# Eight more expert slots ahead of the tail, six of them in the second half's query stage, and the far keys' logits on ScalarE

**Profile.** The page is one execution under the profiler, slowest core; times in us unless marked ns, Lnnn a source line. Parts: engine busy times, 40 slices in busy tenths (PEclk is TensorE's granted clock), DMA queues, the critical chain, the costliest instruction groups (busy, mean ns, idle before and its releaser), DMA issues.

```text
span 2532.6 us, 26006 instructions
## 1 busy us (share of the span) xinstructions
PE 2078.4 (82%) x8796; PEld 1567.8 (62%) x8796; DVE 1757.6 (69%) x3703; ACT 672.9 (27%) x1569; POOL 779.6 (31%) x539
## 2 busy tenths in 40 slices
PE   9999999999999999999999989997554545454454
PEld 7887788887878788777888868885111212121121
DVE  6751240002438789787787978677999999999987
ACT  2104212103442321771320235632111111111110
POOL 0000000000001244454443322135745556455551
PEclk9999999999999999999999999998767777777777
DMA  7764454443446699999999987488999999999996
GB/s 275 280 251 137 152 201 151 156 156 118 117 158 259 264 391 401 361 380 377 421 421 421 407 319 271 183 343 330 421 421 413 422 421 421 421 422 422 422 421 270
DMA packets 115924, 797.81 MB, mean 315 GB/s; under 512 B 14384, under 2 KB 17584, under 8 KB 20432
## 3 DMA queue, kind: packets, MB, share of 16 engines
q0 software_dynamic: 74448, 539.53, 52.2%
q1 hardware_dynamic: 41344, 256.62, 27.5%
HBM read 790.80 MB, written 5.29 MB: 314 GB/s over the span
## 4 chain that ended last, share of the span: by engine, by line
PE 55%; DVE 22%; DMA 12%; issue 7%; POOL 2%; ACT 2%; DVEq 0%; SPq 0%; POOLq 0%; ACTq 0%
PE PS L678 41%; DMA uv<-in_expert_uv,experts 8%; DVE uv L1714 5%; PE PS L675 4%; DMA reg<-in_expert_uv,experts 4%; DVE acc L1743 3%; DVE reg L1714 2%; PE PS L633 2%; DVE ring L1714 2%; POOL uv L606 1%; DMA uv<-x_tokens 1%; PE PS L839 1%; PE PS L843 1%; DVE reg L1655 1%; PE PS L829 1%
## 5 line engine op out<-in xcount | busy, mean ns | idle before, releaser
L678 PE MATMUL PS<-reg,ring 128*128 128x256 f32 x5984 | 1338.7, 383 | 30.5 <-ACT reg L1221 6.8
L678 PEld LDWEIGHTS PS<-reg,ring 128*128 128x128 f32 x5984 | 1134.6, 192 | 201.8 <-issue 44.4
L606 POOL DMA_INDIRECT uv<-in_expert_uv,experts x342 | 547.6, 1601 | 1593.5 <-DVE experts L1696 790.9
L633 PE MATMUL PS<-uv,spare 128*128 128x512 f32 x292 | 192.8, 818 | 236.8 <-ACT spare L1151 236.8
L1743 DVE SCALAR_TENSOR_TENSOR acc<-uv,coef,acc 128x1024 f32<-128x1024 f32 x265 | 340.5, 1285 | 9.4
L633 PEld LDWEIGHTS PS<-uv,spare 128*128 128x128 f32 x292 | 72.5, 263 | 358.4 <-issue 358.4
L1714 DVE CUSTOM_DVE_ANT_0 uv<-uv,h_tok 128x1024 f32<-128x1024 f32 x229 | 271.0, 1219 | 24.8 <-DMA uv<-in_expert_uv,experts 24.8
L1162 ACT ACTIVATE acts<-dots 128x2 f32<-128x2 f32 (+2 forms) x185 | 37.6, 203 | 746.8 <-DVE dots L1714 746.7
L633 PE MATMUL PS<-ring,spare 128*128 128x512 f32 x152 | 111.9, 900 | 90.6 <-ACT spare L1151 90.6
L2037 DVE TENSOR_TENSOR reg<-PS,reg 128x256 f32<-128x256 f32 x16 | 6.7, 422 | 204.8 <-PE PS L678 204.8
L1714 DVE CUSTOM_DVE_ANT_0 uv<-uv,reg 128x1024 f32<-128x1024 f32 x113 | 133.2, 1220 | 13.8 <-DMA uv<-in_expert_uv,experts 13.5
(11 more groups left out here) (294 smaller groups left out, 2038.3 us busy)
## 6 DMA issues: line engine op xcount, KB each, us to landing
ring<-in_weights SPq DMA_DIRECT2D x227, 1024.0 KB, 6.0
uv<-in_expert_uv,experts POOLq DMA_INDIRECT x342, 15.5
kv_half<-reg SPq DMA_DIRECT2D x1, 2052.0 KB, 11.0
reg<-kv_half SPq DMA_DIRECT2D x1, 2052.0 KB, 16.6
reg<-in_x_t SPq DMA_DIRECT2D x2, 1024.0 KB, 6.2
reg<-in_sub_t SPq DMA_DIRECT2D x2, 1024.0 KB, 4.8
reg<-in_expert_uv,experts POOLq DMA_INDIRECT x95, 24.9
toep<-rel_neg SPq DMA_DIRECT2D x11, 128.0 KB, 9.2
```

The costliest lines, as they stand in the source:

```text
L606: gp.indirect_dma_start(UV[r], None, a["expert_uv_2"], bass.IndirectOffsetOnAxis(ap=experts[:, e % 256:e % 256 + 1], axis=0))\
L633: mm = pe.matmul(PS[:, 6 + j, :], diag[:, n % 4, :], UV[BUF[s]][:, D + 512 * j:D + 512 * j + 512], start=begins, stop=ends, **LAX)
L678: mm = pe.matmul(out_tile(n, t), w[:, t * P:(t + 1) * P], mv, start=first and k == order[0], stop=last and k == order[-1])
```

**Timings so far.**

| | before |
|---|---|
| median of 3 runs | 2536.72 us (2535.89 to 2537.2) |
| the profiled execution's own time | 2534.45 us |
| its span in the trace | 2532.6 us |
| TensorE matmul busy | 2078.4 us (82%) |
| VectorE busy | 1757.6 us (69%) |
| ScalarE busy | 672.9 us (27%) |
| GpSimd busy | 779.6 us (31%) |
| HBM read | 790.80 MB |
| expert slots before the tail / in the tail | 206 / 306 |

**Reference program.**

```python
def stick_breaking(q, k, v):
    ...
        z = jnp.einsum('bhtd,bhsd->bhts', q[:, :, t0:t1], k[:, :, :t1]).astype(jnp.float32) * scale
        visible = jnp.arange(t1)[None, :] < jnp.arange(t0, t1)[:, None]
        log_keep = jnp.where(visible, jax.nn.log_sigmoid(-z), 0.0)
        log_between = lax.cumsum(log_keep, axis=3, reverse=True) - log_keep
        w = jnp.where(visible, jnp.exp(jax.nn.log_sigmoid(z) + log_between), 0.0)
...
def peer(h, w_q, sub_keys, expert_u, expert_v):
    ...
        u = jnp.take(expert_u, ib, axis=0)
        act = jax.nn.gelu(jnp.einsum('td,tkd->tk', xb, u).astype(jnp.float32), approximate=False)
        vv = jnp.take(expert_v, ib, axis=0)
        return jnp.einsum('tk,tkd->td', (gb * act).astype(h.dtype), vv)
```

**Modification.**

- The groups of four now reach to slot 192 (before 188), and 214 slots (before 206) come ahead of the tail.
- The last block of `OM` in the second half has two steps behind it instead of one; the query stage has three more (`MORE_QUERY`).
- In the second half's mixed heads the 512 columns of the far keys (those of the first half) are no longer scaled and masked on VectorE: ScalarE copies the stick-breaking logits out of PSUM with their scale (`far_logits`), and its exponent takes the mLSTM columns straight from PSUM with a bias. VectorE keeps the 384 near columns.
- Some semaphores are merged (left out here).

```diff
@@ -116,7 +116,7 @@
 
 
 NS = 4 * NSLOT
-FOUR = ((152, 188),)
+FOUR = ((152, 192),)
 IN_FOURS = set(itertools.chain(*(range(a, b) for a, b in FOUR)))
 GROUPS = [(s, s + (4 if s in IN_FOURS else 2)) for s in range(0, 2 * NSLOT, 2) if s not in IN_FOURS or s % 4 == 0] + [(s, s + 4) for s in range(2 * NSLOT, NS - 4, 4)] \
     + [(NS - 4, NS - 2), (NS - 2, NS - 1), (NS - 1, NS)]
@@ -125,7 +125,7 @@
 GROUP_OF = [g for g, (s0, s1) in enumerate(GROUPS) for _ in range(s0, s1)]
 
 
-FIRST_PE = 206
+FIRST_PE = 214
 
 
 def on_pe(s):
@@ -143,7 +143,7 @@
     if _g - 1 in END_GROUP:
         if END_GROUP.index(_g - 1) < 2:
             ENTRIES.append(-1 - END_GROUP.index(_g - 1))
-NUV0, NUV1, WIDE = 7, 16, 212
+NUV0, NUV1, WIDE = 7, 16, 220
 CHANGE = ENTRIES.index(WIDE)
 BUF, TIMES, BEFORE = {}, {}, {}
 _fills, _held = [0] * NUV1, [None] * NUV1
@@ -157,9 +157,11 @@
 
 NO_STEP = ((BG, 1), (BG, 3), (WO, 3), (DN, 11), (DN, 13), (DN, 14), (DN, 15), (WO2, 3))
 MORE = (2, 6, 10, 14, 18)
-TICKS = [int(hf == 1 and (kind, i) not in NO_STEP) for hf, kind, i in SEQ]
+MORE_MIXED = ()
+MORE_QUERY = (2, 6, 10)
+TICKS = [int(hf == 1 and (kind, i) not in NO_STEP) + (1 if (hf, kind, i) == (1, OM, 1) else 0) for hf, kind, i in SEQ]
 _ends = list(itertools.accumulate(1 + apart for apart in APART))
-STEPS = _ends.index(sum(TICKS) + 4 + len(MORE)) + 1
+STEPS = _ends.index(sum(TICKS) + 4 + len(MORE) + len(MORE_MIXED) + len(MORE_QUERY)) + 1
 assert GROUPS[STEPS][0] <= FIRST_PE and STEPS < GROUP_OF[15 * TOPK]
 
 
@@ -396,6 +397,7 @@
             "gate_mm", "gate_act", "gate_row", "b_xpose", "b_copy", "ones_col"))
         neg_done, z_mm, z_in, sb_ln, sb_sp, r_mm, sb_arg, sb_exp, y_mm, y2_copy = (sem(n) for n in (
             "neg_done", "z_mm", "z_in", "sb_ln", "sb_sp", "r_mm", "sb_arg", "sb_exp", "y_mm", "y2_copy"))
+        ml_far, z_far = sem("ml_far"), sem("z_far")
         ml_qk, ml_bc, ml_arg, ml_exp, ml_p, ml_mm, ml_abs, ml_max, ml_rec, ml_y, ml_sq = (sem(n) for n in (
             "ml_qk", "ml_bc", "ml_arg", "ml_exp", "ml_p", "ml_mm", "ml_abs", "ml_max", "ml_rec", "ml_y", "ml_sq"))
         y2_sum, y2_log, y2_root, y2_norm, y2_xpose, mix_sb = (sem(n) for n in (
@@ -820,6 +822,8 @@
                     o = HD2 * (c % 2)
                     if c:
                         pe.wait_ge(z_in, base + c)
+                        if hf:
+                            pe.wait_ge(z_far, c)
                     if c >= 3 and c % 2:
                         pe.wait_ge(ml_p, mb + c // 2)
                     for kt in range(nkt):
@@ -873,6 +877,8 @@
 
                 def ml_scores(e):
                     pe.wait_ge(z_in, base + min(2 * e + 3, NH2))
+                    if hf:
+                        pe.wait_ge(z_far, min(2 * e + 3, NH2))
                     if e:
                         pe.wait_ge(ml_p, mb + e)
                     else:
@@ -946,14 +952,16 @@
                     if c % 2 == 0:
                         ml_scores(c // 2)
                     else:
-                        pe.wait_ge(ml_arg, 8 * hf + nkt * (c // 2 + 1))
+                        pe.wait_ge(ml_arg, 8 * hf + 2 * (c // 2 + 1))
+                        if hf:
+                            pe.wait_ge(ml_far, 2 * (c // 2 + 1))
                     next(fill)
                     if c == NH2 - 1:
                         ml_values(NML - 1)
                     values(c)
                     if c % 2 and c < NH2 - 1:
                         ml_values(c // 2)
-                    if hf and c % 2 == 0:
+                    if hf and (c % 2 == 0 or c in MORE_MIXED):
                         next(experts_pe)
                 assert next(fill, None) is None
 
@@ -1113,6 +1121,8 @@
                         if t == 0:
                             for _ in range(TICKS[n - 1]):
                                 next(experts_pe)
+                        if hf and m - 2 in MORE_QUERY:
+                            next(experts_pe)
                 side_scores(15)
                 pe.wait_ge(sc_done, 16 * (hf + 1))
                 for g in range(8 if hf else 4):
@@ -1450,11 +1460,21 @@
                 base, mb, nkt = NH2 * hf, NML * hf, 2 * hf + 2
                 ready_for_soft()
 
+                def far_logits(c):
+                    act.wait_ge(z_mm, base + c + 1)
+                    if c >= 2:
+                        act.wait_ge(sb_exp, base + c - 1)
+                    act.activation(zb[c % 2][:, 0:2 * T], PSF[:, 0:2 * T], ACT.Copy, scale=HD2 ** -0.5).then_inc(z_far, 1)
+
                 def soft(c):
                     a_ = ab[c % 3]
+                    if hf:
+                        far_logits(c)
                     act.wait_ge(z_in, base + c + 1)
                     if base + c >= 3:
                         act.wait_ge(y_mm, base + c - 2 if c >= 3 else base)
+                    if hf:
+                        act.wait_ge(z_far, c + 1)
                     act.activation(a_, zb[c % 2], ACT.Abs).then_inc(sb_ln, 1)
                     act.wait_ge(sb_ln, 3 * (base + c) + 1)
                     act.activation(a_, a_, ACT.Exp, scale=-1.0).then_inc(sb_ln, 1)
@@ -1468,8 +1488,13 @@
                         .then_inc(evac_sem(n, t), 1)
 
                 def ml_exps(e):
-                    act.wait_ge(ml_arg, 8 * hf + nkt * (e + 1))
-                    act.activation(wts[:, 0:ncausal(hf)], wts[:, 0:ncausal(hf)], ACT.Exp).then_inc(ml_exp, 1)
+                    act.wait_ge(ml_arg, 8 * hf + 2 * (e + 1))
+                    if hf:
+                        for kt in range(2):
+                            act.activation(wts[:, T * kt:T * kt + T], PS[:, 7, 0:T], ACT.Exp, bias=b_cols[:, kt, e:e + 1])\
+                                .then_inc(ml_far, 1)
+                    near = slice(2 * T * hf, ncausal(hf))
+                    act.activation(wts[:, near], wts[:, near], ACT.Exp).then_inc(ml_exp, 1)
 
                 def pair_copy(pair):
 
@@ -1561,6 +1586,8 @@
                     elif hf:
                         owe(1)
                     settle()
+                    if hf and c in MORE_MIXED:
+                        owe(1)
                     if c == NH2 - 2:
                         for j in range(3):
                             evac_wait(act, NO[hf, OM, j // 2], j % 2)
@@ -2147,7 +2176,9 @@
                     dve.wait_ge(z_mm, base + c + 1)
                     if c >= 2:
                         dve.wait_ge(sb_exp, base + c - 1)
-                    dve.scalar_tensor_tensor(zb[c % 2], PSF[:, 0:ncol], HD2 ** -0.5, neg, ALU.mult, ALU.add).then_inc(z_in, 1)
+                    near = slice(2 * T * hf, ncol)
+                    dve.scalar_tensor_tensor(zb[c % 2][:, near], PSF[:, near], HD2 ** -0.5, neg[:, near], ALU.mult, ALU.add)\
+                        .then_inc(z_in, 1)
 
                 def softplus(c):
                     dve.wait_ge(sb_ln, 3 * (base + c) + 3)
@@ -2159,11 +2190,10 @@
                         dve.wait_ge(ml_mm, mb + e)
                     else:
                         dve.wait_ge(b_copy, 2 * hf + 1)
-                    for kt in range(nkt):
+                    for kt in range(2 * hf, nkt):
                         at_, qs = causal(hf, kt)
-                        mask = neg[:, at_] if kt < 2 * hf else after[:, 0:at_.stop - at_.start]
-                        dve.scalar_tensor_tensor(wts[:, at_], PS[:, 7, qs], b_cols[:, kt, e:e + 1], mask,
-                                                 ALU.add, ALU.add).then_inc(ml_arg, 1)
+                        dve.scalar_tensor_tensor(wts[:, at_], PS[:, 7, qs], b_cols[:, kt, e:e + 1],
+                                                 after[:, 0:at_.stop - at_.start], ALU.add, ALU.add).then_inc(ml_arg, 1)
 
                 def ml_product(e):
                     dve.wait_ge(ml_exp, mb + e + 1)
@@ -2229,6 +2259,8 @@
                         ml_scaled(c // 2 - 2)
                     if c % 2 and c < NH2 - 1:
                         tick(hf, VM if c < 4 else OM, c // 2 % 2)
+                        if hf and c in MORE_MIXED:
+                            next(experts_dve)
                     if c % 2 == 0:
                         if hf:
                             next(experts_dve)
@@ -2269,6 +2301,8 @@
                             top_list(0, 16 * tt + m, TT * m + tt)
                     if m % 2 == 0:
                         tick(hf, PQ, m // 2)
+                    if hf and m - 1 in MORE_QUERY:
+                        next(experts_dve)
                     if (hf, m) == (0, 5):
                         dve.wait_ge(top_done, 5 * 4)
                         routing(0)
```

More of the change, by code:

```diff
@@ L385, in build @@
         corner = sem("corner")
-        rel_loaded, rel_turned, rel_stored, q_turned = (sem(n) for n in (
-            "rel_loaded", "rel_turned", "rel_stored", "q_turned"))
+        rel_loaded, turned, rel_stored = (sem(n) for n in ("rel_loaded", "turned", "rel_stored"))
         s_mm, s_max, s_exp, s_rinv, s_norm, p_xpose, p_copy, pv_mm, y_done = (sem(n) for n in (
@@ L411, in build @@
```

(18 more changed lines are left out.)

**Predicted.** The prediction took DMA to bound the tail and TensorE the second half's dense stages. Its terms, -19.9 + 11 + 1 + 0.2 = -7.7 us, gave 2529 us, range 2518 to 2538.

**After the run.** The kernel needs nearly the same time, 0.16% more.

The changed kernel takes 2540.5 us (median, 2537.42 to 2544.0) against 2536.57 us: the ratio is 1.0016, with a 95% interval of 1.0009 to 1.0022. The change makes the kernel slower, by some 4 us.

A forecast was written before the change was run, and what follows sets the result against it.

The forecast's parts named there:

- TensorE's clock: Start of the query stage: TensorE leaves the output projection's gap at a lower clock, adding 1 us.
- the second step behind OM: Output projection: VectorE's extra sums, dot groups and routing delay the last residual sum; norm and query stage start 11 us later.
- The routing's part: Output projection: routing of the group ending at slot 192 comes ahead of the last residual sum, 5.6 us of VectorE.
- Both fit into what is idle there: Query stage: three steps of about 5.2 us of VectorE each and 6.3 MB of gathers fit into idle time.
- The rival named for the other side: Query stage: eleven steps outrun gathers beside weights, TensorE loses 1 us per block, 8 us more; 2537 us; slower 0.11.
- The tail: DMA-bound tail: eight slots of 1.05 MB leave it, 2.49 us each at 422 GB/s, making it 19.9 us shorter.
- The far logits: Second half's mixed heads: TensorE runs through, so moving far logits from VectorE to ScalarE gains a microsecond at most.

**Why the prediction was wrong.**

A gain of 7.7 us was forecast, and a loss of 3.9 us was measured, outside the range of 2518 to 2538 us. The sum was -19.9 us for the tail, +11 for the output projection, +1 for TensorE's clock, and 0.2 us that it gives no source for; nothing was set down for the three steps in the query stage. Two of its steps failed, both on VectorE's line of work.

- **The main cause of the loss: the second step behind OM, with its three sums, two dot groups and routing ahead of the last residual sum.** The mechanism was seen, but the term was mis-sized: 11 us were forecast (its addends give 10.3), and the output projection with its norm grew from 29.05 to 45.73 us, by 16.7. With this step, the longer groups of four that come with it and the far logits, and no step added in the query stage, the kernel took 2546.74 us against 2536.2; without the step and the longer groups, with all the rest, 2529.09. What the sum left out are, by the traces, the gathers: steps that follow without a pause need the buffer that the step before has only just freed. One such gather took 13.41 us to land beside the query weights, at 423 GB/s, and VectorE waited 1.36 and 3.75 us for the last two slots of a group of four. Where these waits were 1.5 us shorter, with no step added in the query stage, the output projection was 1.5 us shorter too. No run took the waits away. The routing's part was sized rightly: 5.6 us by its rows, and with it moved one group later the output projection was 5.6 us shorter and the kernel took 2535.09 us against 2540.5.
- **"Both fit into what is idle there": the three added steps in the query stage and their gathers were held to cost nothing, as VectorE had idle time.** This step failed too: the stage grew from 71.19 to 80.02 us. The stretch that it was read from, with VectorE busy for 11.58 of 20 us, was the least busy one; over the whole stage before, VectorE was busy for 47.65 us, so 23.5 were idle, and three steps of 5.36 us do fit into that by their sum. The larger part of the growth is a thing that the sum didn't have: with more slots ahead of the tail, the routing that goes with slot 208 falls near the end of the stage, 5.6 us of VectorE between two steps. With no second step behind OM and six slots more ahead of the tail, the stage took 80.78 us with that routing in it, and 73.39 us (the kernel 2523.3 us) with it put into the tail; so the three steps alone cost 2.2 us. From 1711.91 us on VectorE ran step behind step, 5.36 us each, and ScalarE waited up to 5.81 us for dot products, with the query copies that TensorE needed behind them. And 11.34 us of the idle time in the changed kernel stand at the stage's start, ahead of the first Gelu on ScalarE, where no step of this schedule can run; a routing item put there lengthened the stage by 1 us only.
- **The rival named for the other side**, that the query steps outrun their gathers and cost 8 us, had the place right and the cause wrong: ScalarE did wait in front of the query copies, but for VectorE and not for the gathers. VectorE's steps there waited 0.27 us for the Gelu and none for the DMA, and with as many gathers but no late routing TensorE's wait at the stage's end went from 7.15 to 2.23 us. That its 8 us come near the measured 8.8 is chance: they were put at 1 us in every block, and TensorE waited for the copies only at the stage's end, 1.64 and 4.65 us.
- **The tail** was sized rightly: eight slots at 2.49 us are 19.9, and it became 19.7 us shorter; with two slots fewer in it 5.1, with six 15.5.
- **TensorE's clock** cost some 1.5 us where 1 us was set for it. After 16.65 us without a matmul, with a granted clock of 0.51 in that stretch, the first 32 matmuls of the query stage took 9.40 us instead of 8.83. Another 0.9 us lie ahead of them and are part of the 16.7: from the norm's first matmul to the query stage it was 4.24 us instead of 3.30.
- **The far logits** were held to be worth a microsecond at most; the mixed heads are 1.4 us shorter, and with this part alone the kernel took 2535.73 us against 2536.2, which is within the scatter. The Trainium skill, "Perfetto Trace Analysis", section "Optimizing Scalar/DVE Operations", says that work may be moved to ScalarE when VectorE is saturated. The trace agrees: over most of the heads in the kernel before, from 1540 to 1640 us, VectorE was not saturated, at 12 to 17 of 20 us busy with TensorE at 19 to 20 of 20, and the move took away a single wait of TensorE for VectorE, of 1.1 us.

**What to carry to other kernels.**

Work that fills gaps has to be counted on every engine in order of time, from the point where it can start to the point where something waits for it: an engine that is idle for a third of a stage may have that idle time where no step can use it. When a schedule shifts by one step, look at everything that is tied to the step's number: here a routing item moved from a place where it was free to one ahead of a sum on the path, and another came into a stage that was already full. Steps that follow each other without a pause also need their transfers sooner; the time from a buffer's release to its next data has to be in the sum.

**What the runs showed that was not expected.**

A gather of 1 MB took 13.41 us from its issue to the end of its wait while the DMA moved 423 GB/s, where at that rate its bytes alone would take 2.5 us: other gathers and the weights of the coming stage were under way with it. In the kernel before, gathers of this stretch took 6.5 to 18.4 us, and no dot product of the output projection waited for one. And the tail, in which VectorE is busy for 95 of 100 us, took a routing item of 5.6 us for 1.9 us more, by one profile of each kernel.
